# Half of the second block's context features computed among the second layer's experts

**Profile.** One profiled execution on the slowest core, in us unless ns is written; L12 is line 12 of the kernel. 1 busy time (PEld: TensorE's weight loads), 2 busy tenths in 40 slices (PEclk: granted clock), 3 DMA queues, 4 the chain that ended last, 5 costly groups with the idle time before them and its releaser, 6 DMA issues.

```text
span 1793.4 us, 25841 instructions
## 1 busy us (share of the span) xinstructions
PE 1377.1 (77%) x11312; PEld 746.2 (42%) x11312; DVE 433.6 (24%) x984; ACT 238.3 (13%) x491; POOL 25.7 (1%) x46
## 2 busy tenths in 40 slices
PE   7998666676666688897656565655799978999996
PEld 4655232333332244454323232322346645655553
DVE  1664111013100023633101000000216465212112
ACT  2122000010000021521000000000112233100011
POOL 1000000000000000000000000000020000000000
PEclk9998787788887899997878878888899997999998
DMA  9997999999999997959999999999941303899995
GB/s 376 371 367 310 428 423 427 424 426 424 426 424 426 422 351 285 408 188 398 424 426 425 426 423 426 425 425 425 417 141 56 141 12 106 327 420 421 421 420 219
DMA packets 88429, 638.03 MB, mean 356 GB/s; under 512 B 8476, under 2 KB 8476, under 8 KB 42240
## 3 DMA queue, kind: packets, MB, share of 16 engines
q1 hardware_dynamic: 84656, 623.76, 84.7%
q0 software_dynamic: 3664, 12.64, 2.1%
HBM read 635.30 MB, written 1.96 MB: 355 GB/s over the span
## 4 chain that ended last, share of the span: by engine, by line
DMA 47%; PE 46%; DVE 4%; ACT 2%; issue 1%; DVEq 0%; SPq 0%; ACTq 0%; POOLq 0%
PE ps L2056 44%; DMA ring<-in_moe_w_up 30%; DMA ring<-in_moe_w_down 13%; PE ps L2059 2%; DMA ring<-in_ada_w 2%; DMA ring<-in_fc_w_in 2%; ACT work L2414 1%; DVE x L2668 0%; DVE tmp L2666 0%; DMA cols<-in_cols 0%; ACT tmp L2414 0%; ACT L2414 0%; DVE work L1639 0%; DVE work L1658 0%; ACT xn L2414 0%
## 5 line engine op out<-in xcount | busy, mean ns | idle before, releaser
L2056 PE MATMUL ps<-ring,work 128*32 128x256 f32 (+3 forms) x7760 | 779.9, 465 | 334.1 <-DMA ring<-in_moe_w_gate 157.5
L2056 PEld LDWEIGHTS ps<-ring,work 128*32 128x32 f32 (+2 forms) x7760 | 357.3, 132 | 729.4 <-issue 289.1
L2414 ACT ACTIVATE work<-ps 128x256 f32<-128x256 f32 (+3 forms) x188 | 89.2, 479 | 1212.9 <-PE ps L2056 1015.7
L2802 DVE TENSOR_TENSOR work<-work,ps 128x256 f32<-128x256 f32 x32 | 13.5, 422 | 618.8 <-ACT work L2414 618.8
L2056 PE MATMUL ps<-work 32*128 32x256 f32 (+6 forms) x1034 | 136.9, 446 | 15.6 <-ACT work L2414 13.7
L2056 PEld LDWEIGHTS ps<-work 32*128 32x128 f32 (+3 forms) x1034 | 81.2, 201 | 71.0 <-issue 50.9
L2056 PE MATMUL ps<-ring,hT 128*128 128x512 f32 (+1 forms) x224 | 95.1, 587 | 1.5 <-DVE tmp L1603 1.1
L2056 PE MATMUL ps<-ring,condT 128*32 128x512 f32 x576 | 75.1, 637 | 8.1 <-DMA ring<-in_ada_w 8.1
L2056 PE MATMUL ps<-work,xn 128*128 128x128 f32 (+2 forms) x448 | 71.4, 315 | 3.5 <-DVE work L1836 3.4
L2059 PE MATMUL ps<-const,work 128*128 128x128 f32 (+1 forms) x392 | 62.6, 288 | 10.0 <-ACT work L2414 7.4
L2056 PE MATMUL ps<-hT,ring 128*128 128x256 f32 x288 | 65.7, 388 | 4.2 <-DMA ring<-in_fc_w_in 2.5
(11 more groups left out here) (297 smaller groups left out, 667.4 us busy)
## 6 DMA issues: line engine op xcount, KB each, us to landing
ring<-in_moe_w_gate SPq DMA_DIRECT2D x64, 2048.0 KB, 17.0
ring<-in_moe_w_up SPq DMA_DIRECT2D x64, 2048.0 KB, 17.7
ring<-in_moe_w_down SPq DMA_DIRECT2D x128, 1024.0 KB, 15.8
ring<-in_moe_w SPq DMA_DIRECT2D x102, 1024.0 KB, 10.4
ring<-in_ada_w SPq DMA_DIRECT2D x72, 1024.0 KB, 13.6
ring<-in_w_in SPq DMA_DIRECT2D x10, 1024.0 KB, 16.9
ring<-in_fc_w_in SPq DMA_DIRECT2D x6, 1024.0 KB, 15.9
ring<-in_attn_w_qkv SPq DMA_DIRECT2D x6, 1024.0 KB, 20.3
```

The lines of the kernel that those rows point to most:

```text
L2056: return pe.matmul(out, lhsT, rhs, start=start, stop=stop, skip_group_check=True)
L2414: return nc.scalar.activation(out, in_, f, **kw)
L2802: v.tensor_tensor(hid, act, ps[:, 5, 0:SEQ], ALU.mult).then_inc(S("hid_ready"), 1)
```

**Old kernel.**

| what | before |
|---|---|
| median of 3 runs | 1797.34 us (1796.37 to 1797.47) |
| the profiled execution, its span in the trace | 1795.2 us, 1793.4 us |
| PE busy, share of the span | 1377.1 us, 77% |
| chain that ended last, by engine | DMA 47%, PE 46%, DVE 4%, ACT 2% |
| DMA moved | 638.03 MB, mean 356 GB/s |
| PE idle before expert products because gate weights had not landed | 157.5 us, both layers' 32 experts together |

**Reference program.**

```python
hl = rmsnorm(xl, lp['norm1_g']) * (1.0 + sc1_l) + sh1_l
hc = rmsnorm(xc, lp['norm1_g']) * (1.0 + sc1_c) + sh1_c
aq_l, ak_l, av_l, bq_l, bk_l, bv_l, pool_l, hy_l = split_cols(hl @ lp['w_in'])
aq_c, ak_c, av_c, bq_c, bk_c, bv_c, pool_c, hy_c = split_cols(hc @ lp['w_in'])
a_c, a_l = diff_attention(aq_c, ak_c, av_c, aq_l, ak_l, av_l, ...)
b_c, b_l = neighbourhood_attention(bq_c, bk_c, bv_c, bq_l, bk_l, bv_l, ...)
```

**Modification.** The second half of the context features (columns D to D + 512 of `w_in`) is computed during the second layer's experts, in four parts of four products each, behind experts 3, 4, 7 and 8. Its weights are read a second time from HBM, 2 MB, into `side`, a place in the work buffer behind the attention's last used tiles, where the rotated queries `qr` and their neighbours lay. SyncE issues these two transfers behind the attention's output weights and ahead of the ada pieces 16 and 17, once keys and queries have been transposed. The pieces in the ring are unchanged. Several names in the work buffer move to make that place.

```diff
-            pe.wait_ge(S("hcT_ready"), KD)
             pe.wait_ge(S("gate_added"), 4)
             for q in range(4):
-                context(0, q)
-            context(1, 0)
+                context(q)
             transposed_norm(4, 5, 0)
-            for q in range(1, 4):
-                context(1, q)
             h_ready(4)
...
-            for half in range(2):
-                sc_.wait_ge(S("ctx_ps"), half + 1)
-                for T in range(NT):
-                    act_(pc[:, T, 512 * half:512 * half + 512], ps[:, 4 + 2 * half + T, :], ACT.Copy)\
-                        .then_inc(S("in_a_act"), 1)
+            sc_.wait_ge(S("ctx_ps"), 3)
+            for T in range(NT):
+                act_(pc[:, T, 0:512], ps[:, 4 + T, :], ACT.Copy).then_inc(S("in_a_act"), 1)
...
             plain_pieces(P_ATT_OUT, A["attn_w_out"][0])
+            sp.wait_ge(S("kT_ps"), NT)
+            sp.wait_ge(S("qT_ps"), NT)
+            for n in range(2):
+                sp.dma_start(side[:, n, :].rearrange("p (k f) -> p k f", k=4),
+                             dealt_rows(A["w_in_2"][0])[:, n, :, D:D + 512]).then_inc(S("x_loaded"), 16)
             for g in range(16, CBS):
                 ada_pieces(g)
             experts(P_MOE_B, 1)
...
+            def context_part(T, first):
+
+                if first:
+                    pe.wait_ge(S("hcT_ready"), KD)
+                    pe.wait_ge(S("x_loaded"), 48)
+                    pe.wait_ge(S("xe_dve"), 28 + (12, 20)[T])
+                w = side[:, 0 if first else 1, :].rearrange("p (k f) -> p k f", k=4)
+                for kk in range(4):
+                    k = kk if first else 4 + kk
+                    last = mm(ps[:, 6, :], hcT[:, k, P * T:P * T + P], w[:, kk, :], k == 0, k == KD - 1)
+                if not first:
+                    last.then_inc(S("ctx_ps"), 1)
...
+                        if layer and e in (5, 9):
+                            pe.wait_ge(S("in_a_act"), e // 4)
                         pe.wait_ge(S("onehot_ready"), 4 * layer + c + 2)
                         gather(c + 1, u - 1, 6).then_inc(S("side_ps"), 1)
...
+                    if layer and e in (3, 4, 7, 8):
+                        context_part(e // 7, (e + 1) // 4 * 4 == e + 1)
...
+                    if layer and e in (4, 8):
+                        sc_.wait_ge(S("ctx_ps"), e // 4)
+                        act_(pc[:, e // 8, 512:1024], ps[:, 6, :], ACT.Copy).then_inc(S("in_a_act"), 1)
```

More of the change, by code:

```diff
@@ L373, in build @@
         window = attention_area(NT, SEQ)
[L374 to L380, removed]
         vs = attention_area(NT, NKV * HD)
@@ L386, in build @@
         oT = attention_area(KD, SEQ)
+        side_at = attention_area.at
+        qr = attention_area(NT, NH * HD)
+        k2 = attention_area(NT, NKV, 2, HD)
+        rtmp = attention_area(NH * HD)
+        trig = attention_area(2, NT, HD // 2)
+        sgn = attention_area(NT, HD)
+        ang = attention_area(4, NT, HD // 2)
+        posi = attention_area(NT, dt=I32)
+        posf = attention_area(NT)
         sm_ = attention_area(8, 16)
-        rtmp = attention_area(NH * HD)
+        side = Area(side_at)(2, PIECE)
         TOP = W - KD * SEQ - 2 * 2 * 2 * SEQ
@@ L419, in build @@
         plb = block2_area(NT, 512)
-        pc = block2_area(NT, 1024)
         pu = block2_area(NT, SEQ)
@@ L424, in build @@
         pT2 = block2_area(8, P)
+        pT2_end = block2_area.at
+        pc = block2_area(NT, 1024)
+        pc_end = block2_area.at
         kTa = block2_area(2, 512)
@@ L428, in build @@
         late_at = block2_area.at
+        assert experts_area.at <= pT2_end and pc_end <= side_at
         vt = block2_area(NT, SEQ)
@@ L910, in pool_block2 @@
             pool.dma_start(last_gain[:, :], A["final_g"].broadcast_to([P, D])).then_inc(S("last_gain"), 16)
-            pool.wait_ge(S("ctx_ps"), 2)
+            pool.wait_ge(S("ctx_ps"), 3)
             pool.wait_ge(S("rpb_copied"), 16 * NA_H)
@@ L955, in wide_in, with context @@
                 return slot(P_IN2 + q).rearrange("p (k f) -> p k f", k=2)
-            def context(half, q):
-                loaded(pe, P_IN2 + 4 * half + q)
-                c0 = 0 if half else 256
+            def context(q):
+                loaded(pe, P_IN2 + q)
                 for kk in range(2):
@@ L962, in context @@
                     for T in range(NT):
-                        last = mm(ps[:, 4 + 2 * half + T, :], hcT[:, k, P * T:P * T + P],
-                                  wide_in(4 * half + q)[:, kk, c0:c0 + 512], k == 0, k == KD - 1)
+                        last = mm(ps[:, 4 + T, :], hcT[:, k, P * T:P * T + P],
+                                  wide_in(q)[:, kk, 256:768], k == 0, k == KD - 1)
                 if q == 3:
                     last.then_inc(S("ctx_ps"), 1)
-            pe.wait_ge(S("hcT_ready"), KD)
             pe.wait_ge(S("gate_added"), 4)
             for q in range(4):
-                context(0, q)
-            context(1, 0)
+                context(q)
             transposed_norm(4, 5, 0)
-            for q in range(1, 4):
-                context(1, q)
             h_ready(4)
@@ L991, in feature @@
                     if f < 2:
+                        if f == 0 and k % 2 == 0:
+                            loaded(pe, P_IN2 + 4 + k // 2)
                         w = wide_in(4 + k // 2)[:, k % 2, 768 + P * f:896 + P * f]
```

**Forecast.** The prediction took TensorE to set the pace at the second block's start and DMA in the second layer's experts. With the additions hidden, 10.8 us off 1797.3 us gave 1786.5 us, range 1784 to 1791.

**Outcome.** The kernel now needs 0.71% less time.

The changed kernel took 1782.58 us (median of 4 runs, 1781.83 to 1787.13) beside 1797.4 us before; the ratio is 0.9929, 95% interval 0.9912 to 0.9946, that is 9.7 to 15.8 us less. Timed again on another occasion it took 1785.36 us beside 1794.98 us, ratio 0.9938 (0.9919 to 0.9957), 7.7 to 14.5 us less. The profiled executions are 1795.2 us before and 1781.83 us after, spans 1793.4 and 1780.0 us.

The account below looks back on a forecast made before the run.

Parts of the forecast that it names:

- The removal gives 10.8 us: Second block's start: 32 context MATMULs, 13.8 us, leave TensorE's path; own rows' product starts near 1306.7, 10.8 us earlier.
- The added work hides in the wait for gate weights: Second layer's experts: each part of 8 MATMULs, about 4.2 us, fits TensorE's gate-weight wait, 4.9 us per expert.
- The 2 MB fit into the idle time of DMA: The added weight read, 4.9 us at 425 GB/s, should fit where DMA is nearly idle, 767 to 788 us.
- The alternative of 1791 us: Second layer's experts: the 2 MB push their weights back, losing 4.9 us of the gain; no separate chance given.
- What follows shifts as a whole: Behind the own rows' product: all is paced by TensorE or ring places it frees, so it shifts with the start.
- The way to a slower kernel: Experts: four parts pause the weight stream 17 us, the 2 MB cost 4.9 us, giving 1808 us; chance of slower 0.03.

**Why the prediction was right, and where it was off.**

The main cause of the gain is that 16 products of the context, 32 MATMULs of 0.43 us or 13.8 us, left the start of the second block, where TensorE sets the pace. From the experts' last scatter to the product of the block's own rows the traces have 30.57 us before and 20.76 us after, 19.82 us in another execution of the changed kernel. With the removal undone and everything else of the change kept, this stretch was 30.55 us and the gain vanished (ratio 0.9995, 0.9981 to 1.0009). With half of the removed work put back it was 25.19 us, and the gain was 1.6 to 6.5 us.

- **The removal gives 10.8 us.** Right: 9.8 us in the profiled pair and 10.75 us where the scatter ran at full clock as before. Why not 13.8: the removed work had covered the norm and the eviction of the transposes. TensorE now waits 0.20 us for the normed rows (0.85 us where the scatter ran at full clock) and 1.69 us for the eviction, where about 1 us and the eviction had been forecast. The absolute start, forecast near 1306.7, was 1308.68: the experts' last scatter came 0.95 us later, and at a granted clock of 0.50 it took 2.09 us instead of 1.15.
- **The added work hides in the wait for gate weights.** Right, with some luck in its sizes. Behind each of the four experts 3.70 us of products filled a wait for gate weights of 3.92 us (4.88 us at the last) and left about 0.3. A part had been sized at 4.2 us and the wait at 4.9 us, but 4.9 us is what all waits for gate weights of one expert make together on average (157.5 us over 32 experts); against the single wait of 3.92 us a part of 4.2 us would have run over. That a later release of a ring place costs nothing while other transfers are queued held where it happened: with half of the removed work put back, one part ran at a mean clock of 0.63, took 5.74 us and used up its wait, and the second layer's experts still took 513.16 us, no longer than in any other trace. TensorE was busy 9.9 us longer in the experts, and DMA ran at 425 GB/s as before. Cut out of the trace, the second layer's experts took 513.2 to 514.6 us in the five traces with the additions and 513.4 to 514.7 us in the three without. With the additions left out, a kernel measured 1786.75 us beside 1785.36 us with them, timed on the same occasion.
- **The 2 MB fit into the idle time of DMA.** Right: they were issued at 743.78 us without a wait, DMA stayed busy until about 774 us instead of 767, and the next transfers began at 788 as before. The alternative of 1791 us, with the experts' weights pushed back by 4.9 us, did not come about.
- **What follows shifts as a whole.** This step missed in the profiled pair. The tail behind the own rows' product took 475.86 us before and 471.32 us after, mostly because two groups of TensorE's instructions took 10.94 and 10.04 us before, in stretches with a mean clock of 0.86 and 0.83, and 9.24 and 7.17 us at 1.00 after. That is 4.5 us more than forecast in the profiled pair, and nothing ties it to the change: another execution of the changed kernel has a tail of 474.29 us, the kernel with the removal but without the additions 475.95 us in one execution and 472.72 in another, and the kernel with the removed work put back 473.24 us. A part of it too small for these few traces cannot be excluded. The first median, 1782.58 us, lies 3.9 us under the forecast of 1786.5 us; a second timing gave 1785.36 us. The first lies 1.4 us under the range of 1784 to 1791 us, the second within it, and the forecast gain of 10.8 us lies in both intervals (9.7 to 15.8 and 7.7 to 14.5 us).
- **The way to a slower kernel,** the weight stream pausing by the parts' whole length of 17 us, to 1808 us in all, did not occur, for the reason of the second point.

That the gain is time on the path, and not relief for TensorE, is borne out by the kernel in which TensorE idled 9.16 us instead of working: the gain was gone as well (ratio 1.0003, 0.9990 to 1.0017), through a start of 28.23 us and a product behind it that took 2.92 us longer than before. What stays open is what sets TensorE's clock in the tail, which the runs did not isolate. That the additions are quite free is shown only to the resolution of these runs: the intervals of the two kernels with and without them are each about 3 us wide to either side.

**What to carry to other kernels.**

Work that depends on nothing recent is best moved from a stretch where its engine sets the pace into one where another resource does; the Trainium skill, "Perfetto Trace Analysis", section "Optimization Strategy", puts it as interleaving regimes, and here 13.8 us of products went into waits for weights at no price that could be measured. Of what is moved, only the part that covered no other wait comes back: here 10.8 of 13.8 us. Ask of each transfer that comes with the move whether an idle stretch of the queue lies between its issue and its use.

**What was not expected of the hardware.**

The span of single executions spreads by about as much as this change moves it: 25 runs of the kernel before lay between 1791.05 and 1801.13 us, and the scatter that ends the experts began between 1284.12 and 1297.39 us in eight traces. Cutting traces at common events was therefore worth more than comparing spans.

TensorE's clock differed without a difference of work: 32 instructions took 7.17 us at a granted clock of 1.00 in one execution of the changed kernel and 10.07 us at 0.71 in another, with an idle time of 1.14 us ahead of them in both.

A TensorE that waits is not merely late: after 9.16 us of idleness the following product of 64 MATMULs took 30.55 us instead of 27.63, its first 6.34 us at a mean clock of 0.55, near 1.2 GHz.
